# A gated DeltaNet layer whose chunks 1 to 3, sample step and later projections run between the tokens of an expert layer

## The chip, the cores and the metric
One NeuronCore of a Trainium2 chip runs the whole program. The metric is the device time of one execution in microseconds, the median of several runs. A core has TensorE (PE, matrix products), VectorE (DVE), ScalarE (ACT), GpSimd (POOL), the sync engine (SP, which here only starts transfers) and 16 DMA engines. Each engine executes its own instructions in order; they meet through semaphores (`wait_ge`, `then_inc`).

## What is computed
Two layers of a decoder, for a prompt of 512 rows and a sample of 8 rows, model width 1024, all in float32. Cut to what matters here:

```python
# layer 0, mixer: gated DeltaNet, 8 heads of 128, chunks of the prompt
qkv, z, b, a = split(rmsnorm(x) @ w_in)          # q, k, v after a short causal convolution and silu
q, k = l2norm(q) * 128**-0.5, l2norm(k)
A = strict_lower(beta * (k @ k.T) * decay) + I   # per head and chunk
w_v, w_k = solve(A, v * beta), solve(A, k * beta * exp(G))
for chunk in chunks:                             # S: the state, 128 x 128 per head
    u = w_v - w_k @ S
    o = (q * exp(G)) @ S + ((q @ k.T) * decay) @ u
    S = S * exp(G_last) + (k * exp(G_last - G)).T @ u
x = x + (rmsnorm(o) * silu(z)) @ w_out
# the sample: the same recurrence, one step, with 8 x 8 states read from and written to memory
# layer 1, mixer: latent attention (not touched)
# after either mixer: the expert layer (PEER)
xn = rmsnorm(x)
s = (xn @ w_q) . sub_keys                        # 8 heads x 2 halves x 128 keys
idx, gate = product top 16 of each head, softmax # 128 experts for a token, of 16384
x = x + sum_e gelu(xn . u_tab[idx_e]) * gate_e * v_tab[idx_e]
```

The program computes the recurrence in chunks of 128 rows, four for the prompt; the inverse of `A` is built by six doubling steps ("levels") after a seed.

## The kernel before, in words
`gdn_layer` (line 2119) calls one stage after another. Each stage is a block of its own that ends in a barrier of all engines: `norm`, `gdn_in` (the input products, 32 column tiles, result in `F`, 32 x 512 columns on the chip), `gdn_gate`, `gdn_dec` (line 678, the sample's recurrence: 16 groups of four states, two groups per round), `gdn_norm`, `gdn_seq` (line 454) and `out_proj` (line 795). Then `peer(core, 0)` (line 889), `mla_layer` and `peer(core, 1)`.

`gdn_seq` takes two heads at a time, each with its four chunks side by side in a tile of 128 x 512; head pairs are a loop of four rounds. In a level TensorE transposes `U` (`turn(pC, U)`, L553), ACT copies it to `T` (L530), TensorE multiplies by the level's part of `nA`, which POOL has masked (L514, L548), ACT copies the result to `X` (L533), TensorE multiplies by `U`, and DVE adds the product to `U` (L640). The two heads go through this one behind the other, so that one is on TensorE while the other is on ACT or DVE. After the levels a loop over the four chunks carries the state.

`peer` treats 520 tokens in order. For a token POOL starts an indirect transfer (L1261) of the 128 chosen experts' rows of both tables, 128 x 2048 floats = 1.049 MB, into a ring of eight slots. TensorE spreads the token's row over 128 partitions into the single tile `bc` (L1329, two matmuls in bf16 pieces). DVE multiplies and sums (L1310; a second record, the read of the accumulator, bears the same line). After every fourth token ACT takes gelu (L1275), DVE forms the stationary tile `st` (L1290, L1295) and TensorE multiplies with the value half (`acc`, L1342, 16 records), which frees four slots (`pv`).

Between the tokens run "threads": generators for each engine that yield once per token. `PLAN_A` and `PLAN_B` list the tick (token number) at which a stage starts and how many ticks it has. Stages are `front` (norm of x, transposes, query products with 16 weight blocks of 0.5 MB each, `side`, L1213), `rows` (a tile's rows split in three bf16 pieces) and `retrieve` (scores, top 16, indices and gates: 156 DVE operations per tile of 128 tokens, in 84 ticks). Tile t is tokens 128 t to 128 t + 127, tile 4 the sample's 8; tile 0's stages run ahead of the stream (the head). Queries are made in groups `((0,), (1,), (2, 3, 4))`. Within a tick DVE's order is: dot product, thread one (front, rows), thread two (retrieve), and on every fourth tick `weigh` (act, st). TensorE's is: the next token's broadcast, on every fourth tick the values, thread one, thread two.

Of the kernel before, what the change touches and what calls it, by code (L numbers as in the profile page):

```python
# [17 lines left out]

# [12 lines left out]
P = 128  # L31
# [183 lines left out]
def gdn_in(core, xnT, F, Fs, taps, ba):  # L215
# [7 lines left out]
    with Marks(core, "gdn", **{f"landed{w}": 16 for w in range(W)}, small=48, made=1, raw=1, sraw=1, kept=1, conved=1, silu=1,  # L223
               sconv=1, stored=32, bas=1, bac=2, zero=3) as s, ExitStack() as ctx:
# [12 lines left out]
        with nc.Block() as block:  # L237
            @block.sync
            def _(sp):
# [5 lines left out]
                with sp.Fori(1, NC // W) as i:  # L245
                    for c in range(W):
                        after(sp, (made, i * W + (c - W + 1)))
                        sp.dma_start(w[:, c, :, :], core.i["w_gdn"][ds(i * W + c, 1), :, :, :].rearrange("o p k n -> (o p) k n")).then_inc(landed[c], 16)
# [205 lines left out]
def gdn_seq(core, F, cols, gout):  # L454

    nc = core.nc
    LV = LEVELS - 1

    def mask(j):
        return core.const[:, j:j + 1, :].to_broadcast([P, NT, P])

    def flat(tile):
        return tile[:, :, :].rearrange("p t c -> p (t c)")

    def col(kind, h):  # L470
        c = cols[:, kind, :].rearrange("p (t h) -> p t h", h=H)[:, :, ds(h, 1)]
        return c.to_broadcast([P, NT, P])

    with Marks(core, "seq", rowed=8, staged=2, summed=2, diff=4, decay=4, masks=4, normed=6, signed=2,
               crossed=2, turned=2, products=4, scaled=6, seeded=4, flipped=2 * LV, flip_out=2 * LV, lmask=2 * LV, joined=2 * LV,
               joined_out=2 * LV, stepped=2 * LV, grown=2 * LV, wk=2, wk_out=2, u_made=2 * NT, u_out=2 * NT, s_made=2 * NT,
               state=2 * NT, o_made=2 * NT, stored=32, o_square=2, o_stat=6, o_root=2, o_norm=2, o_turned=2,
               gated=2) as s, ExitStack() as ctx:
        def two(name, shape=(P, NT, P)):
            return [core.sbuf(ctx, name, list(shape)) for _ in range(2)]  # L480

        gU, bI = two("gU"), two("bI")
        rk, rq, vT = two("rk"), two("rq"), two("vT")
        kT, qT, qdT = two("kT"), two("qT"), two("qdT")
        eG, dec, nA, qk = two("eG"), two("dec"), two("nA"), two("qk")
        Kb, kd, Vb, u = two("Kb"), two("kd"), two("Vb"), two("u")
        T, U, X = two("T"), two("U"), two("X")
        S = two("S", (P, NT + 1, P))
        st = two("st", (P, 3, NT))
        pA, pB, pC, pD = ([core.psum(ctx, n, [P, NT, P]) for _ in range(2)] for n in ("pA", "pB", "pC", "pD"))  # L490
        at = s.at

        with nc.Block() as block:
            @block.gpsimd
            def _(pool):
                with pool.Fori(0, H // 2) as i:
                    for a in range(2):
                        after(pool, at("joined", i, 0))
                        pool.tensor_tensor(gU[a][:, :, :], mask(C_UP), col(1, 2 * i + a), ALU.mult).then_inc(s["rowed"], 1)  # L499
                        pool.tensor_tensor(bI[a][:, :, :], mask(C_ID), col(0, 2 * i + a), ALU.mult).then_inc(s["rowed"], 1)  # L500
                        pool.tensor_tensor(rk[a][:, :, :], mask(C_ID), col(6, 2 * i + a), ALU.mult).then_inc(s["rowed"], 1)
                        pool.tensor_tensor(rq[a][:, :, :], mask(C_ID), col(7, 2 * i + a), ALU.mult).then_inc(s["rowed"], 1)
# [166 lines left out]
            def _(sp):  # L669
# [4 lines left out]
                sp.wait_ge(s["stored"], 16 * H)  # L674

def gdn_dec(core, Fs, srep, gout, os):


# [1577 lines left out]
```

## Time and profile before
Three runs: 4749.53, 4752.84 and 4752.52 us, median 4752.52. The profiled execution took 4759.28 us in all, 4757.5 from its first to its last instruction.

| Engine | busy us | share of the span |
|---|---|---|
| TensorE matmuls | 3197.3 | 67% |
| VectorE | 2496.4 | 52% |
| GpSimd | 1152.0 | 24% |
| ScalarE | 520.0 | 11% |
| gathers, q0 | 1133.58 MB | 60.8% of the 16 DMA engines' time |

| Stage | from | to |
|---|---|---|
| load, norm, gdn_in, gdn_gate | 0 | 298.3 |
| gdn_dec | 298.3 | 388.6 |
| gdn_norm | 388.6 | 418.5 |
| gdn_seq | 418.5 | 731.8 |
| out_proj | 731.8 | 813.6 |
| peer(0): head | 813.6 | 929.8 |
| peer(0): first to last dot product | 935.5 | 2423.6 |
| mla_layer | about 2440 | 3128 |
| peer(1): first to last dot product | 3253.3 | 4736.3 |

Busy time counts an engine's instructions; waiting for a semaphore is not in it. TensorE's clock has two levels, 1.2 and 2.4 GHz; "granted clock" is its mean in a stretch as a share of the higher one, so that 0.5 is the lower level throughout. A float32 matmul appears as two records. Records of one batch overlap, so the time of a batch is best read from start to start.

### The profile page before, as it was taken

How to read it: one execution, taken by the hardware profiler on the slowest of the kernel's cores; microseconds unless marked ns; L12 is line 12 of the kernel's file. 1: busy time of each engine (PE TensorE's matmuls, PEld its weight loads, DVE VectorE, ACT ScalarE, POOL GpSimd, SP SyncE). 2: the span in 40 equal slices, each digit the busy share in tenths (PEclk: the TensorE clock that was granted, in tenths of full speed). 3: DMA queues.
4: the chain of work that ended last, by engine and by line, in shares of the span. 5: the costliest groups of instructions: out<-in, count | busy, mean ns of one | idle time of the engine just before them, and what ended most of it. 6: DMA issues, size and time to landing. Idle time of an engine off the chain costs nothing. (4 is left out here: it accounts for less than half of the span.)

```text
span 4757.5 us, 44863 instructions
## 1 busy us (share of the span) xinstructions
PE 3197.3 (67%) x15751; PEld 1465.6 (31%) x15751; DVE 2496.4 (52%) x6121; ACT 520.0 (11%) x1186; POOL 1152.0 (24%) x1188
## 2 busy tenths in 40 slices
PE   7977787378566566556568777864776566565665
PEld 6867673235011111111123465543331111111111
DVE  3423441556666566566534433225666665765764
ACT  2212230110000000000012322110100000000000
POOL 0002330023333333333300010002333333333332
PEclk8987888689666666676679888887886666766766
DMA  2220001499999999999941034236999999999997
GB/s 90 71 64 23 2 1 68 144 390 402 372 380 371 375 375 377 380 384 372 375 159 52 0 155 176 77 109 278 378 397 376 377 380 375 382 377 369 383 377 309
DMA packets 214920, 1248.90 MB, mean 263 GB/s; under 512 B 31512, under 2 KB 51232, under 8 KB 79200
## 3 DMA queue, kind: packets, MB, share of 16 engines
q0 software_dynamic: 152448, 1133.58, 60.8%
q1 hardware_dynamic: 62304, 113.20, 7.0%
q8 instruction: 91, 1.49, 0.1%
q14 instruction: 77, 0.63, 0.0%
HBM read 1232.44 MB, written 7.86 MB: 261 GB/s over the span
## 5 line engine op out<-in xcount | busy, mean ns | idle before, releaser
L1310 DVE SCALAR_TENSOR_TENSOR ring<-ring,bc 128x1024 f32<-128x1024 f32 x1040 | 1268.9, 1220 | 1055.6 <-PE bc L1329 800.5
L1261 POOL DMA_INDIRECT ring<-in_uv,idxT x1040 | 996.7, 958 | 2435.4 <-PE acc L1342 1713.8
L1329 PE MATMUL bc<-xb,sel 96*128 96x512 bf16 x2080 | 843.5, 497 | 1048.4 <-DVE ring L1310 1048.1
L1342 PE MATMUL acc<-ring,st 128*32 128x512 f32 x4160 | 854.5, 939 | 44.9 <-DVE st L1295 42.8
L1329 PEld LDWEIGHTS bc<-xb,sel 96*128 96x128 bf16 x2080 | 135.9, 104 | 1811.3 <-DVE ring L1310 1514.7
L1342 PEld LDWEIGHTS acc<-ring,st 128*32 128x32 f32 x4160 | 155.3, 153 | 600.1 <-issue 344.6
L1275 ACT ACTIVATE hg<-hs 128x4 f32<-128x4 f32 x260 | 53.4, 205 | 2365.6 <-DVE ring L1310 2365.6
L1213 PE MATMUL side<-xnT,w 128*128 128x128 f32 (+1 forms) x1536 | 258.6, 320 | 32.1 <-DMA w<-in_w_peer 30.2
L1213 PEld LDWEIGHTS side<-xnT,w 128*128 128x128 f32 x1536 | 219.1, 195 | 87.2 <-DMA w<-in_w_peer 47.7
L269 PE MATMUL acc<-xnT,w 128*128 128x260 f32 x1024 | 228.5, 385 | 5.1 <-ACT inp L305 4.2
L269 PEld LDWEIGHTS acc<-xnT,w 128*128 128x128 f32 x1024 | 195.3, 191 | 38.0 <-ACT inp L305 6.6
L499 POOL TENSOR_TENSOR gU<-const,cols 128x512 f32<-128x512 f32 x8 | 8.4, 1044 | 445.5 <-POOLq L130 418.9
L2072 DVE COPY cT<-b 128x512 f32<-128x512 f32 x64 | 44.2, 691 | 123.3 <-PE b L1889 123.1
L1229 PE MATMUL pS<-sk,q 128*128 128x128 f32 (+1 forms) x320 | 58.0, 340 | 64.1 <-DVE rest L1103 63.4
L1884 PE MATMUL b<-const,c 128*128 128x128 f32 x256 | 68.9, 304 | 43.8 <-DMA c<-in_cache_latent,idx 42.1
L1295 DVE TENSOR_TENSOR st<-hot,act 128x128 f32<-128x128 f32 x260 | 75.9, 292 | 27.9 <-DVE act L1290 1.4
L1310 DVE DVE_READ_ACCUMULATOR ring<-ring,bc 128x1 f32 x1040 | 85.6, 82 | 0.0
L1644 POOL COPY knh<-kn 128x512 f32 x8 | 4.9, 614 | 319.9 <-SPq L1637 229.7
L640 DVE TENSOR_TENSOR U<-pB,U 128x512 f32<-128x512 f32 x48 | 33.2, 691 | 90.5 <-PE pB L548 90.5
L1229 PEld LDWEIGHTS pS<-sk,q 128*128 128x128 f32 (+1 forms) x320 | 50.7, 223 | 86.6 <-DVE rest L1103 64.9
L830 DVE TENSOR_TENSOR x<-bank,x 128x512 f32<-128x512 f32 x16 | 11.1, 692 | 124.9 <-PE bank L819 124.9
L1885 PE MATMUL b<-const,c 128*128 128x128 f32 x256 | 66.4, 294 | 0.0
(436 smaller groups left out, 3675.1 us busy)
## 6 DMA issues: line engine op xcount, KB each, us to landing
w<-in_w_peer SPq DMA_DIRECT2D x96, 512.0 KB, 8.1
ring<-in_uv,idxT POOLq DMA_INDIRECT x1040, 9.6
w<-in_w_gdn SPq DMA_DIRECT2D x32, 512.0 KB, 3.4
xb<-pieces SPq DMA_DIRECT2D x96, 64.0 KB
S<-in_state_ssm SPq DMA_DIRECT2D x16, 256.0 KB, 3.1
out_ssm_s<-S SPq DMA_DIRECT2D x16, 256.0 KB, 3.2
w<-in_w_gdn_out SPq DMA_DIRECT2D x2, 2048.0 KB, 13.5
w<-in_w_mla_out SPq DMA_DIRECT2D x2, 2048.0 KB, 13.4
```

What stands on the lines that cost most here:

```text
L269: last = pe.matmul(acc[c % 2][:, r, :], w[:, c, k, :], xnT[:, k, PART * r:PART * r + PART], start=k == 0, stop=k == KD - 1)
L1213: last = pe.matmul(side[c % 2][:, 0:wide], w[:, use % W, k, :], xnT[:, k, 0:wide], start=k == 0, stop=k == KD - 1)
L1229: last = pe.matmul(pS[:n, p, :], tile[:, 4 * u + p, at:at + n], sk[:, 4 * u + p, :], start=True, stop=True)
L1261: pool.indirect_dma_start(out=ring[:, n % RING, :], out_offset=None, in_=core.i[f"uv{layer}"], in_offset=bass.IndirectOffsetOnAxis(ap=idxT ...
L1275: act.activation(hg[:, k % 2, :], hs[:, k % 2, :], ACT.Gelu).then_inc(s["gelu"], 1)
L1295: dve.tensor_tensor(st[:, k % 2, :, :], one.to_broadcast([P, GRP_C, 32]) if b < NT else one, act4[:, k % 2, :].rearrange("p (c o) -> p c o ...
L1310: dve.scalar_tensor_tensor(ring[:, n % RING, 0:D], ring[:, n % RING, 0:D], 1.0, bc[:, :], ALU.mult, ALU.mult, accum_out=hs[:, k % 2, c:c + ...
L1329: last = pe.matmul(bc[:, HALF * e:HALF * e + HALF], sel[:, r:r + 1].to_broadcast([PIECES * 32, P]), xb[b % 2][:, g, HALF * e:HALF * e + HA ...
L1342: last = pe.matmul(acc[32 * g:32 * g + 32, HALF * e:HALF * e + HALF], st[:, k % 2, c, :], ring[:, n % RING, D + HALF * e:D + HALF * e + HA ...
L1884: pe.transpose(b0[g % 2][:, j, :], c[a][:, BQ * g + j, 0:P], core.ident)
L1885: pe.transpose(b1[g % 2][:, j, :], c[a][:, BQ * g + j, P:], core.ident)
L2072: dve.tensor_copy(cT[g % 2][:, 1, :, :], b1[g % 2][:, :, :]).then_inc(s["half1"], 1)
```

## The change
The prompt's recurrence is turned around: a job is now one chunk of four heads (`HG`), eight jobs in all. Chunk 0's two jobs run in a stage of their own, `gdn_first`, side by side. The six others run in `peer(core, 0)` as thread stages of 25 ticks, one at a time, with the state kept in `S`. `F` now shares its memory with the ring; what chunks 1 to 3 need of it is written to memory during `gdn_in` (`spill`) and read back, 1 MB per job. The sample's recurrence is a thread stage of 42 ticks. Output projections are made per tile group, tile 0's in the head, the others by thread. The tiles of jobs and of the sample's recurrence lie in one area `Z`, which in turn holds the weight slots, `xnT`, `xn` and `junk` of `front`. The groups of queries are four instead of three, in both expert layers, and weights come in units of 1 MB into three slots. POOL's masks become DVE operations. Retrieval takes three DVE operations per tick (five for tile 1 of layer 0) instead of two or fewer. In a tick of DVE the order becomes: dot product, `two` (rows, retrieve), `weigh`, `one` (jobs, sample, projection, front).

```diff
-GROUPS = ((0,), (1,), (2, 3, 4))
+GROUPS = ((0,), (1,), (2,), (3, 4))
@@ gdn_in, SP
+                def save(n):
+                    sp.dma_start(spill[1:, :, n, :].rearrange("c p t -> p c t"), F[:, n, P:].rearrange("p (c t) -> p c t", t=P)).then_inc(s["spilled"], 16)
+                for n in range(W, NC):
+                    sp.wait_ge(made, n - W + 1)
+                    sp.dma_start(w[:, n % W, :, :], core.i["w_gdn"][n]).then_inc(landed[n % W], 16)
+                    if 6 <= n < QKV + 6:
+                        sp.wait_ge(silu, n - 5)
+                        save(n - 6)
...
@@ one job, DVE (each yield ends a tick)
+def seq_dve(dve, jobs):
...
+    for j in range(LV):
+        for c in jobs:
+            if j == 0:
+                after(dve, c.at("turned", 2, 2))
+                dve.tensor_tensor(c.t["Vb"], c.b[1], c.col(0), ALU.mult).then_inc(c.sem("scaled"), 1)
+            if j + 1 < LV:
+                after(dve, c.at("joined", j, LV))
+                dve.tensor_tensor(c.t[("gU", "bI")[(j + 1) % 2]], c.t["nA"], c.mask(C_LEVEL + 2 + j), ALU.mult).then_inc(c.sem("lmask"), 1)
+        yield
+        for c in jobs:
+            after(dve, c.at("stepped", j + 1, LV), c.at("grown", j, LV))
+            dve.tensor_tensor(c.t["U"], c.b[2], c.t["U"], ALU.add).then_inc(c.sem("grown"), 1)
+        yield
+    for c in jobs:
+        after(dve, c.at("u_made", 1))
+        dve.tensor_copy(c.t["u"], c.b[1]).then_inc(c.sem("u_out"), 1)
+    yield
+    for c in jobs:
+        after(dve, c.at("s_made", 1), c.at("o_made", 1))
...
@@ one job, TensorE
+def seq_pe(pe, jobs):
...
+    for j in range(LV):
+        for c in jobs:
+            after(pe, c.at("scaled", 2, 3), c.at("seeded", 2, 2))
+            if j:
+                after(pe, c.at("grown", j, LV))
+            turn(c, c.b[0], c.t["U"]).then_inc(c.sem("flipped"), 1)
+        for c in jobs:
+            after(pe, c.at("flip_out", j + 1, LV), c.at("lmask", j + 1, LV), c.at("scaled", 3, 3))
+            each(c.b[1], c.t[("gU", "bI")[j % 2]], c.t["T"]).then_inc(c.sem("joined"), 1)
+        yield
+        for c in jobs:
+            after(pe, c.at("joined_out", j + 1, LV))
+            each(c.b[2], c.t["X"], c.t["U"]).then_inc(c.sem("stepped"), 1)
+        yield
+    for c in jobs:
+        after(pe, c.at("grown", LV, LV))
+        each(c.b[0], c.t["Kb"], c.t["U"]).then_inc(c.sem("wk"), 1)
+    for c in jobs:
+        first = c.chunk == 0
+        after(pe, c.at("wk_out", 1))
...
+SEQ_TICKS = 24
+DEC_GROUPS = 2 * NS
+DEC_TICKS = 2 * DEC_GROUPS + 10
+
+def plans(mixed):
+    a, b, now, scored = [], [], 0, 0
+    def put(thread, start, ticks, name, arg):
+        thread.append((start, ticks, name, arg))
+        return start + ticks
+    for g in range(1, len(GROUPS)):
+        if mixed:
+            for half in range(2):
+                now = put(a, now, SEQ_TICKS + 1, "seq", 2 * (g - 1) + half)
+            if g == len(GROUPS) - 1:
+                now = put(a, now, DEC_TICKS, "dec", 0)
+            now = put(a, now, OUT_WAIT + 8 * len(GROUPS[g]), "out", g)
+        now = max(now, scored)
+        normed = now + 6 * len(GROUPS[g])
+        now = put(a, now, 6 * len(GROUPS[g]) + 2 * H + 1, "front", g)
+        for t in GROUPS[g]:
+            start = max(normed, P * (t - 1) + 2 if t >= 2 else 0, b[-1][0] + b[-1][1] if b else 0)
+            if t < NT:
+                start = put(b, start, 12, "rows", t)
+            pace = 5 if mixed and t == 1 else 3
+            start = put(b, max(start, now + 1), soft_tick(pace) + 5, "retrieve", (t, pace))
+            scored = start - 5 - PAIR_OPS // pace
...
@@ peer, SP
+        def out_sp(sp, group):
+            if group:
+                sp.wait_ge(s["gated0"], 2 * group)
...
+        def seq_sp(sp, r):
+            chunk, a = r // 2 + 1, r % 2
+            if a:
+                sp.wait_ge(s["gated0"], r)
+            else:
+                sp.wait_ge(s["q_out"], q_before(chunk))
...
@@ the sample's recurrence in peer, DVE
+            for g in range(DEC_GROUPS):
...
+                yield
+                dve.wait_ge(s["d_made"], g + 1)
...
+                dve.tensor_tensor(d_t1[a], side[1 + a][:, :].rearrange("p (j c) -> p j c", j=HG), wide[0], ALU.mult).then_inc(s["d_tmp"], 1)
+                dve.tensor_tensor(d_S1[a], d_S0[a], wide[1], ALU.mult).then_inc(s["d_tmp"], 1)
+                dve.wait_ge(s["d_tmp"], 3 * g + 2)
+                dve.tensor_tensor(d_S1[a], d_S1[a], d_t1[a], ALU.add).then_inc(s["d_tmp"], 1)
+                yield
@@ gdn_layer
-        gdn_dec(core, Fs, srep, gout, os)
         gdn_norm(core, F, cols)
-        gdn_seq(core, F, cols, gout)
-        out_proj(core, lambda k, t: F[:, k, P * t:P * t + P] if t < NT else os[:, k * NS:k * NS + NS], core.i["w_gdn_out"])
+        gdn_first(core, F, cols, gout, S, oT)
+        peer(core, 0, ring, Mix(core.i["w_gdn_out"], spill, S, oT, os, Fs, cols, srep, gout))
```

The plan of layer 0 that `plans` gives, in ticks: jobs 0 to 50, projection of tile 1 50 to 61, its queries 61 to 84, jobs 84 to 134, projection and queries of tile 2 134 to 168, jobs 168 to 218, the sample's recurrence 218 to 260, projection of tiles 3 and 4 260 to 279, queries to 308. Retrieval of tile 1 is at 85 to 123, of tile 2 at 169 to 228, of tiles 3 and 4 at 309 to 427. In layer 1 there is no job: queries at 0 to 23, 65 to 88 and 183 to 212, retrieval at 24 to 83, 142 to 201, 270 to 388.

## Rows read from the trace of the kernel before

**Rows 1.** The page: granted clock and DMA share in 40 slices, in tenths.
```profile
PEclk8987888689666666676679888887886666766766
DMA  2220001499999999999941034236999999999997
```
**Rows 2.** Busy time by stretch: length, each engine with its records, clock, DMA share, GB/s.
```profile
298.30:388.60 90.30, 65.58 (x388) 62.58 (x388) 34.21 (x57) 9.88 (x53) 0.00 (x0) 0.75 0.32 93
...
418.50:731.80 313.30, 248.71 (x1600) 210.91 (x1600) 148.43 (x256) 91.92 (x152) 120.59 (x96) 0.86 0.01 2
731.80:813.60 81.80, 71.51 (x160) 27.67 (x160) 6.89 (x10) 0.00 (x0) 0.00 (x0) 0.92 0.14 52
813.60:929.80 116.20, 44.08 (x300) 39.70 (x300) 64.42 (x242) 13.25 (x28) 0.00 (x0) 0.68 0.34 111
935.50:1189.00 253.50, 195.15 (x1053) 109.00 (x1056) 147.34 (x374) 29.47 (x73) 76.59 (x80) 0.88 0.98 397
1189.00:2423.60 1234.60, 739.17 (x2734) 136.28 (x2726) 777.11 (x1891) 46.57 (x133) 416.47 (x436) 0.67 0.96 374
302.40:385.50 83.10, 64.35 (x384) 61.78 (x384) 31.25 (x48) 7.24 (x47) 0.00 (x0) 0.76 0.32 93
```
**Rows 3.** The same view for line 1310 alone, two records per token.
```profile
935.50:1189.00 253.50, 99.42 (x162) 0.88 0.98 397
1189.00:2423.60 1234.60, 538.00 (x876) 0.67 0.96 374
```
**Rows 4.** Timeline of the plain stream: start us, us, engine, line, operation.
```profile
2304.84 1.22 DVE L1310 SCALAR_TENSOR_TENSOR ring<-ring,bc 128x1024 f32<-128x1024 f32 x1 [0.62 <-PE bc L1329]
...
2306.13 1.03 PE L1329 MATMUL bc<-xb,sel 96*128 96x512 bf16 x2 [1.40 <-DVE ring L1310]
2307.27 1.22 DVE L1310 SCALAR_TENSOR_TENSOR ring<-ring,bc 128x1024 f32<-128x1024 f32 x1 [1.20 <-PE bc L1329]
...
2309.04 0.29 DVE L1295 TENSOR_TENSOR st<-hot,act 128x128 f32<-128x128 f32 x1
2309.52 3.27 PE L1342 MATMUL acc<-ring,st 128*32 128x512 f32 x16
...
2312.72 0.61 PE L1329 MATMUL bc<-xb,sel 96*128 96x512 bf16 x2
```
**Rows 5.** Timeline of TensorE in the stream with queries beside it, full clock.
```profile
1122.09 0.60 PE L1329 MATMUL bc<-xb,sel 96*128 96x512 bf16 x2
1122.53 1.94 PE L1213 MATMUL side<-xnT,w 128*128 128x264 f32 x8
...
1127.56 1.92 PE L1342 MATMUL acc<-ring,st 128*32 128x512 f32 x16 [0.44 <-DVE st L1295]
```
**Rows 6.** Timeline of the recurrence: half clock (first two rows), then a level at full.
```profile
438.33 1.91 PE L548 MATMUL pD<-qT,kT 128*128 128x128 f32 x8
...
440.04 1.06 PE L553 MATMUL pA<-const,kT 128*128 128x128 f32 x4
...
457.18 0.60 ACT L530 ACTIVATE T<-pC 128x512 f32<-128x512 f32 x1 [2.42 <-PE pC L553]
...
457.87 2.02 PE L548 MATMUL pA<-T,bI 128*128 128x128 f32 x16
...
459.03 0.60 ACT L533 ACTIVATE X<-pA 128x512 f32<-128x512 f32 x1 [0.36 <-PE pA L548]
...
459.72 2.01 PE L548 MATMUL pB<-U,X 128*128 128x128 f32 x16
...
460.88 0.69 DVE L640 TENSOR_TENSOR U<-pB,U 128x512 f32<-128x512 f32 x1 [3.55 <-PE pB L548]
...
463.01 2.01 PE L548 MATMUL pA<-T,gU 128*128 128x128 f32 x16
```
**Rows 7.** Timeline of ACT at the start of the stream.
```profile
940.69 1.28 ACT L1275 ACT_TABLE_LOAD   x1
...
945.38 0.21 ACT L1275 ACTIVATE hg<-hs 128x4 f32<-128x4 f32 x1 [3.41 <-DVE ring L1310]
```

More of the change, by code:

```diff
@@ L19 @@
+from collections import namedtuple
 from contextlib import ExitStack
@@ new lines, in queries_sp @@
+        def queries_sp(sp, group, first):
+            for c in range(Q_UNITS):
+                number = group * per_group + per_group - Q_UNITS + c
+                if (number < group * per_group + W_SLOTS) == first:
+                    unit(sp, number, core.i[f"w_peer{layer}"][2 * c:2 * c + 2].rearrange("c p k n -> p c (k n)"), 2)
+                    if not first:
+                        yield
+        def front_sp(sp, group):
+            if not mix:
+                run(queries_sp(sp, group, True))
+            yield from queries_sp(sp, group, False)
@@ L1228, in retrieve_pe @@
                 for p in range(4):
-                    last = pe.matmul(pS[:n, p, :], tile[:, 4 * u + p, at:at + n], sk[:, 4 * u + p, :], start=True, stop=True)
+                    last = pe.matmul(pS[:n, p, :], q[:, 4 * u + p, at:at + n], sk[:, 4 * u + p, :], start=True, stop=True)
                 last.then_inc(s["scored"], 1)
-                for _ in range(PAIR_TICKS if u else PAIR_TICKS // 2):
-                    yield
-            for _ in range(PAIR_TICKS - 6):
+            for _ in range(soft_tick(pace) + 3 - now):
                 yield
@@ L1248, in _ @@
                 sp.dma_start(selc[:, :], core.i["selc"]).then_inc(s["inp"], 16)
+                if mix:
+                    run(out_sp(sp, 0))
                 run(front_sp(sp, 0))
                 run(rows_sp(sp, 0))
-                run(thread(PLAN_A, sp, {"front": front_sp, "rows": rows_sp}))
+                one = thread(plan_a, sp, {"seq": seq_sp, "dec": dec_sp, "out": out_sp, "front": front_sp})
+                two = thread(plan_b, sp, {"rows": rows_sp})
+                for n in range(TOKENS):
+                    next(one, None)
+                    next(two, None)
+                if mix:
+                    sp.wait_ge(s["stored"], 32)
+                    for a in range(2):
+                        sp.wait_ge(s[f"d_kept{a}"], 16 * DEC_GROUPS // 2)
             @block.gpsimd
@@ L1313, in _ @@
                         add(b - 1)
-                    next(one, None)
                     next(two, None)
@@ L1317, in _ @@
                         weigh(k)
+                    next(one, None)
                 add(NT)
```

944 lines of the change are left out of this document (537 added, 407 removed).

## Prediction
> **What bounds the kernel now.** I read the page's slices first: the two expert layers are the long stretches in which the DMA digit is 9 and the granted clock is mostly 6 or 7 tenths [rows 1]. The table by stage then gives the first half its shape [rows 2]: before the first gather lie the sample's recurrence (90.3 us), the prompt's recurrence (313.3) and the output projection (81.8), all with the DMA nearly idle, and then the expert layer's own head (116.2). Then 520 tokens stream. Counting the dot products on DVE (two records each) gives 81 tokens in 253.5 us while query weights still load, and 439 in 1234.6 us, 2.81 us each, later [rows 3].
>
> A DMA share of 0.96 to 0.98 suggests that the bytes bound the stream and that the engines have room. The loop in the timeline says otherwise [rows 4]. One token is a ring between two engines: TensorE broadcasts the row into the single tile bc, DVE takes the dot product from it, and only then may TensorE overwrite bc. Without other work this is 2.43 us per token at the half clock (2304.84 to 2307.27). Every fourth token adds the weights: the stationary tile st starts at 2309.04, the value matmuls from 2309.52 to 2312.79, and only at 2312.72 does the next broadcast start. At the full clock the broadcast takes 0.60 us instead of 1.03 and the sixteen value records 1.92 [rows 5], so 3.7 at the half. Four tokens are then: 1.05 from the dot's end to the values, the values, one broadcast and dot, and two plain tokens. That is 8.9 us at the full clock (1.05 + 1.9 + 0.65 + 1.29 + 2 x 2.0) and 11.9 at the half; at the granted 0.67 of this stretch, a third of the time at full [rows 2], 10.9, against 11.25 measured. So the DMA and the engine loop are level, and whatever makes TensorE or DVE wait for the other in a token is exposed.
>
> **Part 1, outside the stream.** Removed: 90.3 + 313.3 + 81.8 = 485.4 us [rows 2].
> Added: chunk 0 of all eight heads, two jobs in step. The same shapes for one of four head pairs took a quarter of the old stage, 78 us, of which six levels are 31 (457.87 to 463.01 is one) [rows 6]. From the 78 go three steps of the walk over chunks (an estimate from the prices of rows 6: 2.6 each) and 3 us as the masks that POOL made are now DVE operations: 67 us, bounds 58 and 78. The spill of F goes out on SP between weight loads of a stage whose TensorE is busy throughout; only its last stores stand free, 3 us (0 to 10). Token tile 0's projection: its weights (4 MB) queue behind the head's constants, 7 us more of waiting and 14 us for 64 records of the price 71.5/160 = 0.45 us [rows 2], cut into four units at a changing clock: 21 us (14 to 30). Against that, query weights come in twice larger units behind this work and the head no longer waits for them, -6 (0 to -9). Sum outside: -485.4 + 67 + 3 + 21 - 6 = **-400 us**.
>
> **Part 2, the recurrence in the stream.** Per job (one chunk, four heads) there are 25 ticks, a tick being one token; six jobs make 150 ticks. In a tick each engine does its token work first, then its step of the job, in order; so a step on DVE that needs TensorE's step of the same tick waits for dot, broadcast and that step, and the next dot waits behind it on DVE. Prices: a batch of four fp32 matmuls (eight records) 0.86 us at the full clock and 1.71 at the half, four transposes half of that, 0.30 until its reader starts, ACT's copy 0.60, DVE's operation 0.69 [rows 6]; broadcast 0.43 on TensorE, 0.86 at the half [rows 5]; dot with its waits 1.29.
>
> A level is two ticks. Full clock: broadcast 0.48, transposes 0.43, lag 0.30, ACT 0.60, 0.09, batch 0.86 (2.76; the first tick's dot and the next broadcast lie beside it), lag, ACT and start 0.99, batch 0.86, lag 0.30, DVE adds 0.69, dot 1.29: 6.9 us. Half clock, same chain with the second broadcast in the way: 9.45. The value matmuls, whose start waits 1.05 us for gelu and st, add 2.5 or 3.8 us per four ticks. So a level costs 8.15 or 11.35 us, where two tokens cost 5.6 before; six make 49 or 68.
> The 13 other ticks: eight are set by DVE's one to three operations of 0.69 beside the dot (21.4 us in sum, 22.5 at the half clock); five wait for TensorE: three sums (4.3 or 5.6), the products (3.35 or 4.35), wk then u, with ACT between (0.48 + 0.86 + 0.99 + 1.72 + 0.30 + 0.69 + 1.29 = 6.3, or 9.3), state and output (6.0 or 9.05), the last transposes (3.3 or 4.1). With their values 52.8 or 67.3. A job is **102 us at the full clock and 135 at the half**; 25 tokens were 70. The 1 MB of F that a job reads is asked for at its start and used in its fourth tick, 9 us later; in that time the gathers move two thirds of what they did, so I price it at nothing (0 to 2 us per job).
>
> Which clock? The sample's recurrence, with the same small bursts between waits on DVE and TensorE 77% busy, had 0.76; the plain stream, 60% busy, 0.67 [rows 2]. A job's TensorE work (21 batches, 8 of transposes and four sums, 25 us at full, plus 22 of token work) fills 46% of 102 us or 70% of 135: between those rows; I take 0.71, which is 42% of the time at full. A job is then 121 us, six 727 us (bounds 610 and 812).
>
> The retrieval for tile 1 runs at five operations per tick beside chunk 2 (38 ticks), tile 2's at three beside chunk 3 (50 ticks). An operation is about 58/156 = 0.37 us (the head's DVE time less its 6 us of norms) [rows 2], so 1.9 or 1.1 us per tick, partly in DVE's waits for TensorE: I take 0.8 and 0.35, together 47 us (bounds 15 and 130, the last if nothing hides it).
>
> **Part 3, the sample's recurrence: 42 ticks.** Per group two ticks: eight records and the token (2.0 or 2.6), then eight records, three DVE operations of 0.65 to 0.69 [rows 2] and the dot (5.0 or 6.3), values 1.25 or 1.9: 8.25 or 10.8, at 0.71 9.7. Sixteen groups 156, ten other ticks 29: 185 us (158 to 204). Its states (8 MB in and out) fit in the DMA time left over.
>
> **Part 4, projections and queries of tiles 1, 2, 3+4: 116 ticks.** They bring no long chains, but bytes: three times twelve 1 MB units, 37.7 MB, all asked for only after the last job of the chunk, as their slots lie under its tiles. With 116 gathers of 1.049 MB: 159.4 MB at the 397 GB/s of the old stretch with query loads [rows 2] is 401 us (bounds 327, the token pace, and 440).
>
> **Part 5, the 212 other ticks** at 2.82: 598, and 18 for three operations per tick instead of two in 118 of them: 616 us.
> Stream: 727 + 47 + 185 + 401 + 616 = 1976 us against 1488: **+488**.
>
> **Part 6, the second layer** gets four query groups instead of three. The old loads, 16.8 MB, cost 253.5 - 81 x 2.81 = 26 us [rows 3], so 8.4 MB more cost 13; the denser retrieval 0.1 us in 216 ticks, 22; the head gains 6: +29 (0 to 55).
>
> **Sum:** -400 + 488 + 29 = +117 us on the profiled execution's 4759.3 (span 4757.5): 4876. That execution is 6.8 above the median 4752.5, so **4869 us**.
>
> **Tables on ACT.** Each job puts an Exp and a Sqrt between the gelus. In the trace the table for gelu is loaded in 1.28 us at 940.69, and the gelu comes only at 945.38, when its dot is there [rows 7]: ACT is idle in the stream, so I price it at nothing. The Trainium skill (ScalarE: Activation LUTs, What ACT_TABLE_LOAD costs) counts about 2.66 us for each switch of set; with four switches in each of six jobs that would be an estimate of 64 us, if they stood on the path. The 1.28 of the row agrees with its load; its drain no row shows.
>
> **Rivals.**
> *Faster: the work feeds TensorE and its clock stays full* (0.20). For: when queries ran beside tokens the clock was 0.88 and pairs of records followed one another without a gap [rows 2, 5]. Against: those were independent matmuls, while here each batch waits for ACT or DVE. All of parts 2 and 3 at full: seq 610, retrieval 60, sample 158: stream 1845, +357; total -14, 4738 us. The point is a job of 102 us; with the projections at the token pace too (-74) it is 4664.
> *Bytes alone bound it* (0.08): everything fits under the gathers. 545 MB of gathers and 52.5 MB of weights, spill and states at 374 GB/s [rows 2] are 1599 us, +111; total -260, 4492. For it speaks the DMA share; against it the loop of rows 4.
> *Half clock throughout* (0.12): jobs 812, retrieval 35, sample 204: stream 2068, +209 in all, 4961.
> *Tables on the path* (0.05): ACT is not idle where the jobs copy through it; four loads of 1.28 in six jobs, 31 us: 4900.
>
> **How the numbers follow.** My forecast, a job of 112 to 130 us, has 0.51; around it results go from 4800 to 4940. With half clock and tables, slower has 0.68. Faster has the two rivals' 0.28; what lies within 0.2% (9.5 us, about what a measurement of this kernel can tell from no change), the edge between the clock rival and mine, has 0.04. The range 4670 to 4980 leaves out the bytes rival and little above; the likeliest case's own is 4800 to 4940.
>
> **What would show it.** Right: the first gather about 400 us earlier (near 530); dots 4.5 to 5.2 us apart in ticks 0 to 50, 84 to 134 and 168 to 218, with DVE waiting for TensorE's batches; DMA share there near 0.6; a granted clock near 0.7. Near 3.5 us and DMA share 0.98 in the projections' ticks. Wrong: a clock of 1.0 in the jobs, or DVE's waits for TensorE short because values and broadcasts ran earlier than I order them; dots at 2.8 throughout would show the bytes rival. A stall at token 128, where retrieval ends five ticks before its tile, would be a cost that I have left at nothing.

## The result, and the profile after

The changed kernel takes 4834.01 us (median of four runs, 4809.57 to 4849.53) against 4752.68 for the kernel before on the same chip (four runs, 4749.53 to 4755.17): a ratio of 1.0167, interval 1.0123 to 1.021. It is slower by 1.7%, and it is 35 us faster than the 4869 forecast. Its runs lie 40 us apart where those of before lie 6 apart. The execution that was profiled is the fastest of the four, so what follows adds up to +50 us (4807.6 against 4757.5), 31 us less than the medians say (+81).

The page's slices come first, to be held against [rows 1]. The first expert layer starts 8% of the span earlier, and its DMA digits, once all 9, are now 5 to 8 in three places.

```profile
PEclk9978677877877787666688988877676686666676
DMA  3313467857966899999921043139899999999997
```

The table by stretch (length, busy time and records of PE, PEld, DVE, ACT and POOL, granted clock, DMA share, GB/s) names these places. The dot products of the changed kernel are those of line 1567; stretches that are ticks are cut at them. The rows are: the end of the norm stage and chunk 0 of the recurrence (which starts at 334.6), ticks 0 to 25 and 25 to 50 (chunk 1's two jobs), ticks 50 to 61 and 61 to 84 (projection and queries for tile 1), ticks 85 to 134 (chunk 2 with a retrieval), 168 to 218 (chunk 3 with a retrieval), 218 to 260 (the sample's recurrence) and 260 to 279 (the third projection). The last row is the whole stream of the second layer.

```profile
330.00:407.96 77.96, 60.66 (x389) 50.35 (x389) 47.27 (x78) 22.50 (x37) 0.00 (x0) 0.85 0.00 1
...
547.00:651.00 104.00, 71.48 (x350) 38.05 (x350) 55.81 (x104) 14.73 (x26) 22.94 (x26) 0.76 0.68 269
651.00:762.20 111.20, 75.73 (x350) 40.03 (x350) 55.68 (x105) 16.16 (x27) 24.93 (x26) 0.75 0.62 241
762.20:808.40 46.20, 32.52 (x99) 10.66 (x100) 15.52 (x31) 0.62 (x3) 12.22 (x14) 0.76 1.02 407
808.40:884.20 75.80, 62.06 (x398) 41.19 (x400) 37.16 (x67) 13.33 (x32) 18.84 (x20) 0.86 1.00 389
887.00:1138.00 251.00, 159.94 (x732) 88.94 (x732) 167.04 (x439) 33.69 (x56) 49.91 (x51) 0.73 0.56 217
1256.00:1488.00 232.00, 148.95 (x748) 80.91 (x748) 158.80 (x419) 30.73 (x53) 50.07 (x52) 0.78 0.64 246
1488.00:1664.30 176.30, 122.82 (x638) 73.88 (x642) 97.92 (x186) 12.70 (x23) 40.77 (x40) 0.72 0.81 295
1664.30:1723.70 59.40, 52.48 (x180) 13.07 (x181) 26.28 (x48) 0.82 (x4) 18.80 (x20) 0.87 1.02 415
...
3257.16:4786.01 1528.85, 946.46 (x4038) 263.41 (x4038) 937.26 (x2265) 78.20 (x222) 494.49 (x516) 0.70 0.95 372
```

Two kinds of tick are plain. Where a job of the recurrence runs, 25 tokens take 104 to 128 us at a DMA share of 0.56 to 0.68: the gathers wait for the engines. Where only weights and matmuls are added, the share is 1.00 to 1.02 at 389 to 415 GB/s: the engines wait for the bytes. (A share reads up to 1.02 in these rows; why, no row says.)

The balance, profiled execution against profiled execution, from the first dot product to the last of each layer:

| | before | after | difference | forecast |
|---|---|---|---|---|
| start to first dot | 935.5 | 547.0 | -388.5 | -400 |
| stream, first layer | 1488.1 | 1882.5 | +394.4 | +488 |
| between the streams | 829.7 | 827.6 | -2 | in the next line |
| stream, second layer | 1482.9 | 1528.8 | +46 | +29 |
| span | 4757.5 | 4807.6 | +50 | +117 |

Inside a job the trace shows the turn-taking that was forecast. The timeline (start us, us, engine, line, operation, idle before and its releaser), one level at the full clock:

```profile
592.72 0.69 DVE L673 TENSOR_TENSOR Z<-side,Z 128x512 f32<-128x512 f32 x1 [6.39 <-PE side L743]
...
593.32 1.21 DVE L1567 SCALAR_TENSOR_TENSOR ring<-ring,bc 128x1024 f32<-128x1024 f32 x1
...
594.60 0.60 PE L1586 MATMUL bc<-xb,sel 96*128 96x512 bf16 x2 [1.92 <-DVE ring L1567]
...
595.04 0.60 PE L748 MATMUL side<-const,Z 128*128 128x128 f32 x4
...
595.68 0.60 ACT L720 ACTIVATE Z<-side 128x512 f32<-128x512 f32 x1 [7.37 <-PE side L748]
596.33 1.16 PE L743 MATMUL side<-Z 128*128 128x128 f32 x8 [0.69 <-ACT Z L720]
...
597.52 0.60 ACT L724 ACTIVATE Z<-side 128x512 f32<-128x512 f32 x1 [1.25 <-PE side L743]
598.17 1.16 PE L743 MATMUL side<-Z 128*128 128x128 f32 x8 [0.25 <-ACT Z L724]
599.37 0.69 DVE L673 TENSOR_TENSOR Z<-side,Z 128x512 f32<-128x512 f32 x1 [2.83 <-PE side L743]
599.98 1.21 DVE L1567 SCALAR_TENSOR_TENSOR ring<-ring,bc 128x1024 f32<-128x1024 f32 x1
```

TensorE can't start the turn at 595.04 before the dot product is over, since its broadcast must come first; DVE can't start the dot at 599.98 before TensorE's last batch, since its own addition (599.37) stands ahead of it. From dot to dot over the level 6.66 us pass, in which two plain tokens would take 5.6. Over the two jobs of chunk 1 (the table of waits, ticks 0 to 50: engine, line, waited for, us in total, times, longest) this wait of DVE is 55 us:

```profile
POOL ring L1516 <- PE acc L1599: 155.8, 12, 22.1
PEld bc L1586 <- DVE ring L1567: 76.3, 35, 7.7
...
DVE Z L673 <- PE side L743: 55.2, 12, 6.9
...
DVE Z L677 <- PE side L802: 13.2, 2, 7.1
...
DVE S L687 <- PE side L812: 10.3, 2, 5.2
...
DVE ring L1567 <- DMA ring<-in_uv,idxT: 7.8, 2, 5.8
```

The last row is the only one in which a dot product waits for its data: 8 us of 215. So 79 us of DVE's waits (55.2 + 13.2 + 10.3) stand behind a matmul of the same tick. That is an order written down in the program, and it can be changed.

### The profile page after: what moved, and what is told of

The parts are those of the page before. It is cut to its first block and busy times, and to the rows that moved or that the text cites. A ratio compares the mean times of both kernels' runs of the same rounds, so it can differ in the third digit from the quotient of the medians.

```text
span 4807.6 us, 44751 instructions
## 1 busy us (share of the span) xinstructions
PE 3213.6 (67%) x16263; PEld 1540.4 (32%) x16263; DVE 2554.6 (53%) x6187; ACT 540.0 (11%) x1183; POOL 1036.6 (22%) x1092
## 2 busy tenths in 40 slices
DMA packets 240762, 1291.13 MB, mean 269 GB/s; under 512 B 31736, under 2 KB 63744, under 8 KB 105024
## 3 DMA queue, kind: packets, MB, share of 16 engines
q0 software_dynamic: 152448, 1133.58, 60.2%
## 5 line engine op out<-in xcount | busy, mean ns | idle before, releaser
L1599 PE MATMUL acc<-ring,st 128*32 128x512 f32 x4160 | 837.4, 921 | 72.2 <-DVE st L1550 71.6
L1418 PE MATMUL side<-Z 128*128 128x128 f32 (+1 forms) x2048 | 267.3, 289 | 36.4 <-DMA Z<-in_w_peer 34.2
L1418 PEld LDWEIGHTS side<-Z 128*128 128x128 f32 x2048 | 258.6, 202 | 78.3 <-DMA Z<-in_w_peer 47.4
L743 PE MATMUL side<-Z 128*128 128x128 f32 x768 | 134.7, 332 | 29.0 <-ACT Z L720 24.7
L743 PEld LDWEIGHTS side<-Z 128*128 128x128 f32 x768 | 119.3, 235 | 66.9 <-ACT Z L720 35.2
L2143 PE MATMUL b<-const,c 128*128 128x128 f32 x256 | 69.8, 306 | 43.3 <-DMA c<-in_cache_latent,idx 42.4
L1383 PE MATMUL side<-Z,oT 128*128 128x512 f32 x128 | 72.4, 702 | 34.5 <-DMA Z<-in_w_gdn_out 34.5
L673 DVE TENSOR_TENSOR Z<-side,Z 128x512 f32<-128x512 f32 x36 | 24.9, 691 | 130.6 <-PE side L743 129.0
```

Source lines behind the costliest of these rows:

```text
L743: last = pe.matmul(out[:, h, :], lhs[:, h, :], rhs[:, h, :], start=True, stop=True)
L1383: last = pe.matmul(side[out_bank(group, c, j)][:n, :], lhs, w[number % W_SLOTS][:, HALF * k:HALF * k + HALF], start=row == 0, stop=row == ...
L1418: last = pe.matmul(side[c % 2][:, 0:wide], w[number % W_SLOTS][:, at:at + P], xnT[:, k, 0:wide], start=k == 0, stop=k == KD - 1)
L1599: last = pe.matmul(acc[32 * g:32 * g + 32, HALF * e:HALF * e + HALF], st[:, k % 2, c, :], ring[:, n % RING, D + HALF * e:D + HALF * e + HA ...
L2143: pe.transpose(b0[g % 2][:, j, :], c[a][:, BQ * g + j, 0:P], core.ident)
```

## The experiments

All ratios are to the kernel before on the same chip; the intervals are 95%. Where two kernels of this study are compared, the difference of their medians is given. The kernel before took 4752.68 us beside the changed kernel, 4764.79 beside the first four experiments (13 runs) and 4760.98 and 4761.48 beside the others, so such a difference to the changed kernel is 8 to 12 us smaller than what the two kernels' distances to before give.

**skewed: DVE takes TensorE's result one tick later.** In a job the addition to U moves to the start of the next tick, so that the next dot product stands behind a batch that ended long before; the copy of u and the update of the state shift with it (the reduction stays in its tick, which it now shares with the update). In the sample's recurrence DVE gets one more tick of distance.

```
 for j in range(LV):
     for c in jobs:
         if j == 0: ... Vb ...
+        else:
+            grow(c, j - 1)          # U += step j-1, was the last thing of level j-1
+    yield
+    for c in jobs:
         if j + 1 < LV: ... next level's mask ...
     yield
-    for c in jobs:
-        grow(c, j)
-    yield
+for c in jobs: grow(c, LV - 1)
+yield
...
 # sample's recurrence, DVE, before its groups
+yield
```

> The changed kernel with one thing different: DVE takes a TensorE result of the jobs at the start of the next tick, not at the end of the same one (the add that ends a level, the copy of u, the update of the state, and the three operations of the sample's recurrence); the operations, their number and the number of ticks stay. My theory (DVE's waits for TensorE inside a tick make the price of a job): a level's two ticks fall from 6.9 to about 5.1 us at the full clock and from 9.45 to about 7.1 at the half, 2 us in each of 36 levels, 3 us in each job's closing, 1.6 in each of 16 groups of the sample: about 115 us off, near 4720; a job near 95 us instead of 104 to 111. Rival (TensorE and DVE are simply full in these ticks, 68% and 52% busy with a half clock for a part): the time stays within 20 us of the changed kernel.

Measured: 4683.87 us (4678.48 to 4694.02), 0.9836 (0.9809 to 0.9864), and 150 us below the changed kernel, more than the 115 that were expected (81 below before instead of 81 above is 162); the profiled executions are 124 apart (4683.7 against 4807.6): the first layer's stream is 128 shorter, and 123 of these lie in the 150 ticks of the jobs (701 to 578 us). So the order in which DVE takes TensorE's results is shown to be a large part of the price of the jobs, and more than the change lost lay in it. The two rows are ticks 0 to 50 and ticks 218 to 260:

```profile
549.00:717.50 168.50, 124.01 (x700) 63.83 (x700) 111.74 (x206) 30.58 (x53) 48.36 (x52) 0.87 0.85 329
1371.60:1540.00 168.40, 121.55 (x650) 75.35 (x650) 94.67 (x181) 11.11 (x21) 38.95 (x41) 0.71 0.83 302
```

A job of chunk 1 went from 108 to 84 us, with the DMA share up from 0.65 to 0.85. The timeline shows why: DVE's addition (line 664 here) comes at 596.16 without waiting, while in the changed kernel its like waited 4.6 us on average (55.2 in 12) for TensorE.

```profile
591.58 1.21 DVE L1574 SCALAR_TENSOR_TENSOR ring<-ring,bc 128x1024 f32<-128x1024 f32 x1
...
594.97 1.16 PE L749 MATMUL side<-Z 128*128 128x128 f32 x8 [0.25 <-ACT Z L730]
...
596.16 0.69 DVE L664 TENSOR_TENSOR Z<-side,Z 128x512 f32<-128x512 f32 x1
596.82 1.22 DVE L1574 SCALAR_TENSOR_TENSOR ring<-ring,bc 128x1024 f32<-128x1024 f32 x1
```

The table of waits has for that addition, over both jobs:

```profile
DVE Z L664 <- PE side L749: 4.6, 3, 1.6
```

A level without values is 5.24 us from dot to dot instead of 6.66; with them, from one addition to the next, a level is 6.1 us on average in both jobs instead of 8.7 and 9.8. The granted clock rose with it, from 0.75 to 0.87 over the 50 ticks and from 0.84 and 0.72 to 1.00 within the levels. So the gain has two parts. At an equal clock the order is worth 1.3 to 1.4 us of a level: 6.66 against 5.24 at the full one, and 10.0 against 8.7 in the first job of chunk 2, where the clock was 0.77 and 0.79. The rest of the 2.6 to 3.7 us per level came together with the clock, and no run takes the two apart.

The part on the sample's recurrence was a miss here: 176 us became 168, not 150. The profiles of the later kernels with the same code have 173 (skewed_two) and 155 (skewed_two_fed) in these 42 ticks, at a clock of 0.70 to 0.74 all, so its gain varies from 3 to 21 us by something that the clock's rows don't tell.

**fewer_bytes: is it the weights in the ticks of projections and queries?** The weight units of tiles 1 to 4 in the first layer bring a quarter of their bytes, in runs a quarter as long; the rest of each slot keeps old data, so that this kernel computes other numbers and gathers other experts than the changed one, in the same quantity (1133.58 MB).

```
+n = UNIT // k // (4 if mix and number >= per_group else 1)
-sp.dma_start(w[slot].rearrange(...), src)
+sp.dma_start(w[slot].rearrange(...)[:, :, 0:n], src[:, :, 0:n])
```

> The changed kernel, but in layer 0 the weight units of the projections and queries of tiles 1 to 4 bring a quarter of their bytes (28 MB less; three quarters of each slot keep old data). My theory (these 116 ticks are bound by the bytes of weights and gathers): they fall from 396 us towards the token pace, 330 to 345, so 50 to 65 us off. Rival (TensorE's own matmuls in these ticks, 1.7 to 1.9 us at the full clock beside 0.9 of token work, hold the pace): less than 15 us off.

Measured: 4791.02 us (ten runs, 4769.68 to 4799.91), 1.0046 (1.0029 to 1.0063), 43 less than the changed kernel. The 116 ticks go from 395.4 to 361.4 us: 34, less than the 50 to 65 that were expected. The table by stretch shows ticks 50 to 61, 61 to 84, 260 to 279 and 279 to 308 of this kernel:

```profile
770.10:811.10 41.00, 31.75 (x99) 10.39 (x100) 15.47 (x30) 0.62 (x3) 12.18 (x13) 0.71 1.00 383
811.10:881.60 70.50, 58.35 (x398) 38.67 (x400) 36.93 (x66) 13.07 (x32) 18.76 (x20) 0.93 0.92 334
...
1656.50:1711.40 54.90, 50.72 (x179) 12.86 (x172) 26.28 (x49) 0.82 (x4) 18.74 (x20) 0.90 1.01 392
1711.40:1797.90 86.50, 70.38 (x458) 40.64 (x460) 47.16 (x88) 17.43 (x39) 26.27 (x28) 0.88 1.00 374
```

The page counts 28.3 MB less over the whole kernel (1262.82 against 1291.13), which at 397 GB/s would have been 71 us. Half of that came. The DMA share is still full in three of the four stretches, at a lower rate (374 to 392 GB/s against 392 to 415), and only beside the queries, ticks 61 to 84, is there room (0.92). TensorE's waits for weights in these four stretches fell from 24 to 8 us. So the bytes of the weights are part of what these ticks cost, and not all: 116 gathers at 397 GB/s would be 307 us, and the ticks take 361. Whether the rest is the lower rate of the shorter runs or TensorE's own work (busy 58 of 70 us beside the queries) no run tells. The jobs, beside which no weights are asked for, did not get faster (107 and 114 us).

**retrieval_two: what does the denser retrieval cost in the second layer?** Three operations per tick back to two:

```
-pace = 5 if mixed and t == 1 else 3
+pace = 5 if mixed and t == 1 else 3 if mixed else 2
```

> The changed kernel with two retrieval operations per tick in layer 1 (85 ticks per tile instead of 59), nothing else. If the denser retrieval costs what I booked (0.1 us in 216 ticks), 20 us off in layer 1, whose stream went from 1483 to 1529 us. Rival (the fourth group of queries, 8.4 MB and its matmuls, is the whole difference): no change beyond 5 us.

Measured: 4803.15 us (4799.41 to 4811.27), 1.0091 (1.0065 to 1.0116), 31 below the changed kernel; the second stream is 1503.9 us instead of 1528.8. Of the +46 there, 25 are the pace; the other 21 go with what else is different in that layer (a fourth query group, weight units of 1 MB, DVE's order within a tick), which no run takes away. Single executions of the same second layer lie 8 us apart (1528.8, 1535.4 and 1536.1 in the changed kernel, fewer_bytes and skewed), so both figures are good to some 8 us.

**before_fed and before_fed_less: does the clock set the pace of a plain token?** Both are the kernel before, with matmuls whose result nobody reads put behind the broadcast in three tokens of four. The first adds twelve records in every such token, the second six, from token 84 on.

```
 if n % GRP_C == GRP_C - 1:
     values(n // GRP_C)
+else:                              # before_fed_less: elif n >= 84
+    for g in range(6):             # before_fed_less: range(3)
+        pe.matmul(spare[:, 0:256], core.ones, <128x256 of constants>, start=True, stop=True)
```

> The kernel before, with six float32 matmuls of 256 columns, from constants into a spare PSUM bank, after the broadcast of three of every four tokens: work that nobody reads, in time in which TensorE waits for the dot product. My reading of the plain stream (engine loop and DMA are level, the loop at 8.9 us per four tokens at the full clock and 11.9 at the half): the granted clock rises from 0.67 to above 0.9, the loop falls under the transfers, tokens go from 2.81 to about 2.65 us, some 80 us off per layer. Rival (374 GB/s is what the gathers can do): the clock rises and the time stays within 20 us. Other rival (the added matmuls stand in the way of the next broadcast): slower by up to 0.5 us per token, 400 us.

> The kernel before with half of that added work: three float32 matmuls of 256 columns after the broadcast, in three of four tokens and only from token 84 of each layer on, where no queries run. The last run showed that six of them are twelve records of 0.215 us, 2.6 us, longer than the token loop; three are 1.3 us and end before the dot product does. My reading (loop and DMA level): the clock rises to 0.9 or more, tokens from 84 on go from 2.81 to 2.65 to 2.70 us, 100 to 140 us off in both layers. Rival (374 GB/s is the gathers' own limit): within 20 us of the kernel before. Other rival (added work still in the way): slower.

Measured: before_fed 5017.26 us (5013.94 to 5021.76), 1.0538 (1.0512 to 1.0563): 252 us more than before, not 80 less per layer, as its second rival had it. before_fed_less 4562.85 us (4561.51 to 4563.74), 0.9581 (0.9564 to 0.9598): 198 us less than before, well above the 100 to 140 that were expected. One view of the same window, before_fed first, then before_fed_less:

```profile
1189.00:2330.00 1141.00, 1132.80 (x5949) 789.71 (x5948) 692.44 (x1721) 40.59 (x121) 358.76 (x380) 1.00 0.93 355
```
```profile
1189.00:2330.00 1141.00, 923.55 (x4700) 483.83 (x4697) 778.40 (x1893) 46.77 (x134) 415.31 (x436) 0.99 1.00 405
```

Before, this stretch had 0.67 and 374 GB/s [rows 2]. Both give TensorE its full clock, but in before_fed it is busy all the time: its fill is on the path. The timelines tell where the limit is. Twelve records end after the dot product, and the next broadcast waits for them:

```profile
2305.69 0.60 PE L1330 MATMUL bc<-xb,sel 96*128 96x512 bf16 x2
...
2306.13 2.75 PE L1361 MATMUL spare<-const 128*128 128x256 f32 x12
...
2306.40 1.22 DVE L1311 SCALAR_TENSOR_TENSOR ring<-ring,bc 128x1024 f32<-128x1024 f32 x1 [0.78 <-PE bc L1330]
...
2308.72 0.60 PE L1330 MATMUL bc<-xb,sel 96*128 96x512 bf16 x2
```

Six end before the dot does, and what a dot now mostly waits for is its row:

```profile
2206.06 0.61 PE L1330 MATMUL bc<-xb,sel 96*128 96x512 bf16 x2 [0.23 <-DVE ring L1311]
...
2206.51 1.46 PE L1361 MATMUL spare<-const 128*128 128x256 f32 x6
...
2207.27 1.22 DVE L1311 SCALAR_TENSOR_TENSOR ring<-ring,bc 128x1024 f32<-128x1024 f32 x1 [1.07 <-DMA ring<-in_uv,idxT]
```

The table of waits says the same of the whole window: before, the dot products waited 293 us for the broadcast (243 times) and 85 for their row (90 times); in before_fed_less 57 us for the broadcast (61 times) and 260 for the row (292 times). So in the kernel before the engine loop, not the DMA, set the pace: 2.81 us per token became 2.59, and the gathers rose from 374 to 405 GB/s. In before_fed a dot waited 393 us for the broadcast (353 times). Its loss is not all from plain tokens: of the 127 us that its first stream is longer, 80 fall in the first 84 tokens, where queries run; in the others a token took 2.93 us against 2.82. "The DMA and the engine loop are level", in the prediction's first part, was too kind to the loop. The Trainium skill (Perfetto Trace Analysis, Identifying the Most-Contended Engine) says that for DMA one should go by the HBM's utilization instead of occupancy, which 16 engines make misleading. The trace agrees: the share was 0.96 before, with 8% more to be had.

**changed_fed, skewed_two, skewed_two_fed: is it the change or its order that costs?** skewed_two is skewed with the pace of retrieval_two. The fed ones put three such matmuls (six records) into the ticks in which no job, sample, projection or query stage runs (three of four of them; a retrieval may run there):

```
+elif not any(start <= n < start + ticks for start, ticks, name, _ in plan_a):
+    for _ in range(3):
+        pe.matmul(side[2][:, 0:256], core.ones, <128x256 of constants>, start=True, stop=True)
```

> The skewed kernel with two retrieval operations per tick in layer 1. The two gains seen apart are 150 and 31 us against the changed kernel; they lie in different layers and should add: about 25 to 30 us below the skewed kernel, 4655. If the skewed kernel's layer 1 differs only by chance, no change.

> The same with the three added matmuls in the plain ticks, in which no job, projection or query of the plan runs (layer 0 from tick 308, layer 1 outside its three query stages). If feeding TensorE's clock helps as I read the loop: 50 to 100 us below the run without it; if the gathers are at their limit: no change.

> The changed kernel, jobs in their original order and with its retrieval pace, and the three added matmuls in its plain ticks alone (as in the skewed run with them). It asks whether the change costs more once the plain token is cheap. My reading (a job has its own chain, 104 to 125 us, whatever the plain token costs): the jobs' ticks stay at 4.2 to 5.2 us, the plain ones fall to 2.6; 220 ticks of layer 0 and 350 of layer 1 gain 0.15 to 0.25 us each, 110 us off: near 4720, against 4563 for the kernel before with the same feeding, so 3.4% slower instead of 1.7%. Rival (feeding lifts the rest too, through the clock): jobs fall as well, below 100 us.

| kernel | us | to before | first stream | second stream |
|---|---|---|---|---|
| changed | 4834.01 | 1.0167 (1.0123 to 1.021) | 1882.5 | 1528.8 |
| skewed_two | 4657.34 | 0.9775 (0.9755 to 0.9794) | 1771.7 | 1507.1 |
| changed_fed | 4655.05 | 0.9772 (0.9747 to 0.9797) | 1840.9 | 1430.9 |
| before_fed_less | 4562.85 | 0.9581 (0.9564 to 0.9598) | 1390.6 | 1391.8 |
| skewed_two_fed | 4491.24 | 0.9443 (0.9417 to 0.9468) | 1691.7 | 1405.4 |

The gains add up: 177 us from the skew and the pace, as expected, another 166 from the feeding, where 50 to 100 were expected. changed_fed was expected near 4720 and came out 65 lower: its jobs stayed (108 and 111 us), as expected, but the plain ticks after the last queries fell from 609.4 to 554.7 us and the second stream by 98. With both sides fed where their plans leave room (before in 436 ticks of the first layer, the changed kernels in 212), the change as it was made is still 2.0% slower than before (0.9772 / 0.9581), and the skewed one, with its second layer's retrieval at two operations per tick, 1.4% faster (0.9443 / 0.9581). So the idea of running the recurrence under the gathers is worth something, but only with the order changed. skewed_two_fed is the fastest kernel here, 5.6% below before.

**skewed_fed_jobs: does the clock matter inside the jobs too?** skewed_two_fed, with one more such matmul in three of four ticks in ticks 0 to 50, and one or two in ticks 224 to 252.

> The skewed, fed kernel with feeding also inside ticks 0 to 50 (two of the jobs; one matmul of 256 columns, 0.43 us at the full clock, before the job's step, in three of four ticks) and in ticks 224 to 252 (the sample's recurrence; one or two). If the half clock is a large part of what a job still costs (my formula: up to 25 us of it), these two jobs fall from 83 and 87 us to below 78 and the sample's ticks from 155 to below 140. If the chain of waits is all, the added 0.43 us stand in front of the job's step and the jobs get 5 to 15 us longer.

Measured: 4498.03 us (4494.43 to 4501.8), 0.9454 (0.9436 to 0.9471), no gain. The two rows are ticks 0 to 50 of skewed_two_fed and of skewed_fed_jobs:

```profile
549.00:720.00 171.00, 124.17 (x700) 64.73 (x700) 112.13 (x207) 30.59 (x53) 48.03 (x52) 0.87 0.84 325
```
```profile
549.00:720.00 171.00, 134.11 (x778) 76.46 (x776) 113.38 (x210) 30.79 (x54) 46.32 (x50) 0.92 0.85 329
```

The clock rises from 0.87 to 0.92 and the two jobs take 169.0 us instead of 170.6. In the sample's recurrence (ticks 218 to 260) they take 166.6 us at 0.81 in the fed ticks, where the kernels without this fill took 155, 168 and 173 at 0.70 to 0.74: within their own spread. The rise is small, since the levels of these two jobs already ran at 1.00 before it, and the added matmuls stand ahead of the job's own step. So more clock by this means gives nothing here; what is left looks like the chain of batches and copies, which is argued and not shown.

## Why the prediction was right

**The mechanism held.** Slower, since jobs of small dependent matmuls in a loop of two engines cost more than the prologue that they leave; the waits of DVE on TensorE's batches, the dots 4.3 to 5.1 us apart in the jobs' ticks (4.5 to 5.2 forecast), the DMA share near 0.6 (0.56 to 0.68) and the ticks of projections near 3.5 us (3.41 on average) are in the trace; skewed shows the first cause, fewer_bytes the second in part. The forecast of the time was 0.7% high. That close it is by some luck: of the change itself +117 was forecast, +81 came by the medians and +50 in the profiled execution, where 94 us too many for the stream were partly offset by 12 too few outside it and 15 too few for the second layer. By its steps:

**Outside the stream:** -388.5 for -400. Chunk 0 took 73 us (334.6 to 408.0) for 67, and the norm stage ahead of it, as long as before, started at 304.5 instead of 298.3, 6 us for the spill's 3. The head with the first projection went from 121.9 to 139.0 us, 17 for 15; in it TensorE waited 15.2 us for the projection's weights where 7 were priced. The 14 us of the projection's matmuls were put down to 64 records at 0.45 us, which would be 29; the trace has 32 records there, so the figure was right and the count was a slip.

**The jobs** are the term that was mis-sized: 727, and 47 for the retrieval; measured 215 + 254 + 232 = 701 for both, 73 less. Alone a job took 104 and 111 us instead of 121. The six levels were right: from one addition to U to the next, 8.7 us on average in the first job and 9.8 in the second, against 8.15 at the full clock and 11.35 at the half, which is 9.75 at the granted 0.75 (the levels alone had 0.84 and 0.72, for which it is 9.2 and 9.9). The other 13 ticks were not: about 52 us in either job (104 - 6 x 8.7; 111 - 6 x 9.8), the price put down for the full clock, where 60 was due at this one. The clock was 0.75, 0.73 and 0.78 for an assumed 0.71, between the two rows from which it was read. The retrieval cost 39 us in chunk 2 (254 against 215) and 17 in chunk 3, together 56 for 47. The 1 MB of F, priced at 0 to 2 us per job, made DVE wait 10 us in all six.

**The sample's recurrence** took 176.3 us for 185, and **projections and queries** 395.4 for 401, the nearest of the terms. **The other ticks** took 609.4 for 616. In the stream the errors have one sign: jobs, sample, projections and plain ticks all came out below their price. That bytes alone set the 401 is not borne out in full: with 28.3 MB less, 71 us at that rate, the ticks gave up 34.

**The second layer** cost 46 in its stream and gave back 2 before it, 44 for 29. The pace alone made 25 for 22; what is left, priced as a fourth query group at 13, came to about 21, and the head gave 2 for 6.

**Tables on ACT:** nothing, as priced. In ticks 0 to 50 the loads are these (lines 1530, 736 and 712: gelu back, Sqrt, Exp), with no idle time ahead of them:

```profile
L1530 ACT ACT_TABLE_LOAD x4 | 5.1, 1283 | 0.1
L736 ACT ACT_TABLE_LOAD x2 | 2.6, 1283 | 0.0
...
L712 ACT ACT_TABLE_LOAD x1 | 1.3, 1283 | 0.0
```

Seven loads, 9 us of ACT in 215, in an engine that then waits for DVE, while DVE's waits for gelu come to 4 us in twelve: the load at 754.35 runs while DVE is still making st and the reduction, and its Sqrt comes at 755.76, behind DVE's 755.56. The 64 us that the switches would make at the price in the Trainium skill (ScalarE: Activation LUTs, What ACT_TABLE_LOAD costs) are not there. Nor does the trace show the whole 2.66 us of a switch where one stands between two operations that follow each other: in the gate stage ACT ends one at 296.35, loads the table in 1.28 us and starts the next at 297.67, 1.32 us in all.

**The rivals.** Full clock: no, 0.73 to 0.78 in the jobs; what it would have given in their original order no run shows. skewed_fed_jobs raised it in the skewed order alone, and two profiled executions with the same jobs hint that it would be something: the levels of the first one took 8.7 us each at 0.84 in the changed kernel and 9.5 at 0.75 in retrieval_two. Bytes alone: no, with the share at 0.56 to 0.68 in the jobs, though the ticks of projections come near it. Half clock: no, by the same 0.73 to 0.78. Tables on the path: no. There was no stall at token 128: the three gaps after it are 8.8, 7.9 and 7.5 us, as in the closing ticks of the other jobs.

**Left open:** why the changed kernel's runs spread over 40 us (before spread over 28 in its 13 runs beside the first experiments; in two profiled executions of kernels whose first layer is the same, this one and retrieval_two, its stream took 1882.5 and 1899.2 us, with the jobs 3 us apart each); why the sample's skewed ticks gave back 3, 8 or 21 us; how the gain of the skew parts into order and clock; and what the 21 us of the second layer that are not the pace consist of.

## What to carry to other kernels

When work is laid between the steps of a loop that two engines take in turns, let the consumer take the other's result one step later than it is made: the same instructions in that order, with the clock that rose along, were worth 150 us here, where the plain interleaving lost 81. Before hiding work under a "DMA-bound" stream, find out whether the DMA is the bound: a share of 0.96 was 8% below what the same queues moved once the engine loop was quicker. And a low granted clock can be bought back with unread matmuls in the idle gaps, as long as they end before the engine is needed again: 1.5 us of them in three of four plain tokens gave 4.2%; 2.8 us, put beside the queries too, cost 5.4%.

## What the hardware showed that was not expected

The granted clock of the plain stream rose with matmuls that compute nothing. With six more records per token in three tokens of four the stretch went from 0.67 [rows 2] to 0.99, the upper of its two levels (2.4 GHz) nearly throughout, and the broadcast that every dot product waits for took 0.60 us there nearly each time, not 0.60 or 1.03. That a kernel whose DMA share was 0.96 gains 198 us by more work on another engine was the surprise. A smaller fill where TensorE already had dependent batches (0.87 to 0.92) gave nothing. The Trainium skill (Perfetto Trace Analysis, Matmul Optimizations) says that the matmul engine's power scales with its utilization and that matmuls should run back to back; the clock of these rows agrees (0.67 to 0.99).
